# Hymba layer on eight cores: feed-forward splits at most four slots ahead, row steps of a block in front of the splits, last block in another order

## The chip, the cores and the metric

The kernel runs on the 8 cores of one Trainium2 chip, in one launch. Its time is the device time of the slowest core in microseconds, the median of three runs: 671.6 us (670.49 to 673.36). The cores exchange nothing; each reads all weights from HBM.

## The reference

One layer of a hybrid decoder on 512 tokens of width 2048, float32: an RMS norm, one combined projection, gated linear attention beside sliding-window attention, an output projection with a residual, then the part that the change touches, a feed-forward network with a convolution in its gate branch, and a last norm.

```python
def conv_ffn(x, w_gate, w_up, conv_w, conv_b, w_down):
    gte = x @ w_gate                              # 2048 -> 5632
    gp = jnp.pad(gte, ((0, 0), (CONV_WIDTH - 1, 0), (0, 0)))
    conv = conv_b
    for tap in range(CONV_WIDTH):                 # 3 taps over the tokens
        conv = conv + conv_w[tap] * gp[:, tap:tap + S]
    h = jax.nn.silu(conv) * (x @ w_up)
    return h @ w_down                             # 5632 -> 2048

h = h + conv_ffn(rms_norm(h, ffn_norm[l]), w_gate[l], w_up[l], conv_w[l], conv_b[l], w_down[l])
return rms_norm(h, final_norm)
```

## The kernel before

Each core owns 64 tokens, with 2 more in front of them for the convolution, and streams every weight through SBUF in slots of 1 MB (128 partitions, four column groups c of 512 floats). The slots are numbered w = 0 to 187. Slots below 56 are the projections and the attention; slots 56 to 187 are the feed-forward network, 132 in all. Its 5632 hidden columns are 11 blocks of 512. A block has 4 gate slots, 4 up slots and 4 down slots. The list `FFN` (line 61) gives the order: in blocks 1 to 9 the gate and up slots of block b are mixed with the down slots of block b - 1, so the first down slot of a block is used in position 5 of the next. In the last group, slots 172 to 183, the order is "gate up gate gate up gate up up down down down down", with the down slots of block 9, and slots 184 to 187 are the down slots of block 10.

**The ring of loads.** SP issues the loads in slot order, one DMA each (line 553). In the feed-forward part there are 12 places (`raw_own` x5, `sums`, `scored`, `decay`, `late` x2, `gated`, `mixed`), and the order of a group is 12 slots, so a load takes the place of the slot 12 before it. For a gate slot SP waits until PE has used it, for an up or a down slot until its split is done.

**The splits.** A gate slot is multiplied by PE as it lies (`DIRECT`, line 1396). The weights of up and down slots are first split into a high and a low part of type float32r: ACT writes the high part (`split_hi`, line 695), DVE the difference (`split_lo`, line 963), PE multiplies both (up: line 1406, down: line 1414). There are three whole buffers for them. `FREE_AFTER[q]` is the number of pieces that PE must have used before the buffer of piece q is free, and ACT waits for it in `split_hi`. A piece is a whole slot here, half a slot in slots 184 to 187. `SPLIT_AT[p]` lists the pieces that are split in step p of the programs of ACT and DVE: piece q in step max(FREE_AFTER[q], FRONT - 2, q - AHEAD), with AHEAD = 8. ACT and DVE go through the same steps s = 4w + c, and nothing but the waits of what they do ties them to PE's place.

**The row steps of a block b.** Let G be the block's last gate slot and U its last up slot (`LAST_OF`; `ended(w - n, kind)` is true in step w = G + n or U + n). In the order of the data:

- ACT copies the gate rows out of PSUM at G + 1 (`ffn_rows`, line 841), PE turns them at the end of slot G + 1 (`turn_gate`), DVE scales them into `gateT` at G + 2 (`gate_columns`, lines 1181 and 1182).
- ACT starts the convolution at G + 3 (`conv_start`, line 851), DVE adds two taps at G + 3 (`conv_taps`, line 1191), ACT applies SiLU at G + 4 (`conv_silu`, line 858), GpSimd multiplies by the norm's factor at G + 4 (`silu_scale`, line 650).
- ACT copies the up rows at U + 1 (line 843), PE turns them at the end of slot U + 1 (`turn_up`, line 1525).
- DVE multiplies both into `hidden` at U + 3 (line 1204), ACT writes its high part into `hiddenT` at U + 3 (`hidden_hi`, line 862), DVE its low part at U + 4 (`hidden_lo`, line 1208). The first down slot of the block waits for `hid_lo`.

In a step, `ffn_rows` stands ahead of the splits; `gate_columns`, `conv_start`, `conv_taps`, `conv_silu`, `hidden`, `hidden_hi` and `hidden_lo` stand behind them.

**The end.** GpSimd issues the copy of `fgain` (the last norm's gains, 0.5 MB) in step 180 of its program, behind `silu_scale(9)`, line 674. After the last down slots ACT and DVE add the halves (`y_low`, `y_sum`, line 1280), ACT squares them (line 870), GpSimd multiplies three quarters by `fgain` (line 679) and computes `rstd` (line 681), and two DMAs store the result.

Of the kernel before, what the change touches and what calls it, by code (L numbers as in the profile page):

```python
# [45 lines left out]
FB = DFF // NW  # L46
# [14 lines left out]
FFN = []  # L61
for _b in range(FB):
    _kinds = ("gate up gate up gate up gate up" if _b == 0 else
              "gate up gate gate up gate up up down down down down" if _b == FB - 1 else
              "gate up gate up gate down up down gate down up down").split()
    for _i, _kind in enumerate(_kinds):
        FFN.append((_kind, _b - (_kind == "down"), _kinds[:_i].count(_kind)))
FFN += [("down", FB - 1, _j) for _j in range(4)]
NSLOT = W_FFN + len(FFN)
LAST_OF = {(_kind, _b): W_FFN + _i for _i, (_kind, _b, _j) in enumerate(FFN) if _j == 3}  # L70
ENDS = {_w: _what for _what, _w in LAST_OF.items()}

# [10 lines left out]
def upto(w):  # L85

    return PIECE_AT.get((w, 0), len(PIECES))
# [39 lines left out]

FRONT = upto(W_SM)

AHEAD = 8  # L130
SPLIT_AT = [[q for q in range(FRONT, len(PIECES)) if q not in UNSPLIT and max(FREE_AFTER[q], FRONT - 2, q - AHEAD) == p] for p in range(len(PIECES))]


LOADS = []
# [56 lines left out]
def build(nc, xw, xt, xq_in, pos, wsm, ws, wa_in, wau_in, par_in, cst_in, sinks, final_norm, out):  # L191
# [492 lines left out]
    def _(act):  # L684
# [187 lines left out]
        for s in range(4 * NSLOT):  # L872
            w, c = s // 4, s % 4
            for kind in ("gate", "up"):
                if c == 0 and ended(w - 1, kind) is not None:
                    ffn_rows(kind, ended(w - 1, kind))
            for g in range(2):
                if s == S_MIXS[g] + 1:
                    mix_swa_hi(g)
                if s == 4 * (W_GG + 4 * g + 4) + 1:  # L880
                    gate_silu(g)
                if s == S_OSQ[g]:
                    gla_squares(g)
                if s == S_MIXG[g] + 1:
                    mix_gla_hi(g)
            for q in splits_at(s):
                split_hi(q)
            if s == 4 * W_SM + 2:
                act.wait_ge(cst_loaded, 16)
                rotary_sines()  # L890
            if s == S_SV:
                window_values()
            if s in S_Z:
                for h in range(2):
                    z_part(2 * S_Z.index(s) + h)
            if s in S_SQOUT:
                swa_rows(S_SQOUT.index(s))
            if s == S_SOFTPLUS[0]:
                softplus_exp()
            if s == S_SOFTPLUS[1]:  # L900
                softplus_log()
            if s == S_KHI:
                keys_hi()
            if s == S_QHI:
                queries_hi()
            if s == S_DECAY:
                decays()
            if s == S_SQT:
                swa_columns(0)
                swa_columns(1)  # L910
            if s == S_GQOUT:
                gq_out()
            for n in range(2):
                if s == S_A[n] + 1:
                    scores_hi(2 * n)
                    scores_hi(2 * n + 1)
            for j in range(4):
                if s == 4 * (W_XT + j + 1) + 1:
                    attended_hi(j)
            for i in range(2):  # L920
                for half in range(2):
                    if s == S_EXP[i][half]:
                        swa_exp(i, half)
                if s == S_EXP[i][1]:
                    swa_sink(i)
                if s == S_PT[i]:
                    swa_pT(i)
            for n in range(4):
                if s == 4 * (W_FFN - 2 + n):
                    u2_split_hi(n)  # L930
                    h_square(n)
            if c == 0 and ended(w - 3, "gate") is not None:
                conv_start(ended(w - 3, "gate"))
            if c == 0 and ended(w - 4, "gate") is not None:
                conv_silu(ended(w - 4, "gate"))
            if c == 0 and ended(w - 3, "up") is not None:
                hidden_hi(ended(w - 3, "up"))


        for n in range(4):  # L940
# [16 lines left out]
    def _(dve):  # L957
# [253 lines left out]
        for s in range(4 * NSLOT):  # L1211
# [14 lines left out]
            for g in range(2):  # L1226
                if s == S_MIXS[g] + 1:
                    mix_swa_lo(g)
                if s == S_OSQ[g] + 1 - g:
                    gla_ms(g)  # L1230
                if s == S_GATED[g]:
                    gla_gated(g)
                if s == S_MIXG[g] + 1:
                    mix_gla_lo(g)
            for q in splits_at(s):
                split_lo(q)
            if s == S_STAT:
# [22 lines left out]
            for i in range(2):  # L1260
# [4 lines left out]
                    swa_den(i)  # L1265
                if s == S_PV[i]:
                    swa_out(i)
            if c == 0 and ended(w - 2, "gate") is not None:
                gate_columns(ended(w - 2, "gate"))
            if c == 0 and ended(w - 3, "gate") is not None:  # L1270
                conv_taps(ended(w - 3, "gate"))
            if c == 0 and ended(w - 3, "up") is not None:
                hidden(ended(w - 3, "up"))
            if c == 0 and ended(w - 4, "up") is not None:
                hidden_lo(ended(w - 4, "up"))

        for n in range(4):
            col = slice(NW * n, NW * n + NW)
# [382 lines left out]
```

## Time and profile before

| what | value |
| --- | --- |
| median of 3 runs | 671.6 us (670.49 to 673.36) |
| the profiled execution's own time | 670.36 us |
| its span on the slowest core (core 6) | 668.6 us |
| spans of all cores | 664.9 to 668.6 us |
| granted TensorE clock, mean, core 6 | 0.928 |
| PE busy | 615.9 us, 92% |
| DVE, ACT, POOL busy | 387.0 us (58%), 343.6 us (51%), 106.6 us (16%) |
| DMA queue of SP | 200.07 MB, 88.2% of 16 engines' span |
| HBM read over the span | 301 GB/s |

The profile is one execution, read on its slowest core; times in it are counted from the span's start. A group of the page gives the busy time of the same instruction on all its slots; a timeline gives single instructions. Idle time of an engine counts only where that engine, or what it feeds, sets the end.

### The profile page before, as it was taken

Reading aid. Unit: us, or ns where it says so; the run is one execution under the profiler, and the core shown is the slowest. Engines: PE = TensorE matmul, PEld = TensorE weight load, DVE = VectorE, ACT = ScalarE, POOL = GpSimd, SP = SyncE. Lnnn points to the kernel's source line nnn. Section 1 sums busy time; section 2 is a strip of 40 time slices with the busy share of each in tenths; the row PEclk is TensorE's granted clock in tenths of the full one; section 3 lists DMA queues with packets and bytes.
Section 4 is the critical chain, followed back from the end, with each engine's and each line's share of the span. In section 5 each row is a group of like instructions: output and inputs, shape, how many; then the busy total and the mean of one; then the engine's idle time right before and its main releaser. Section 6 shows DMA issues by size and latency. Waiting matters only on the chain.

```text
span 668.6 us, 6553 instructions; the slowest of 8 cores (664.9 to 668.6 us)
## 1 busy us (share of the span) xinstructions
PE 615.9 (92%) x2488; PEld 380.6 (57%) x2488; DVE 387.0 (58%) x449; ACT 343.6 (51%) x399; POOL 106.6 (16%) x78
## 2 busy tenths in 40 slices
PE   3999999999999899999999969999899989989854
PEld 2788733348997464455565537555565547355633
DVE  2896214043788788455666555574655565463683
ACT  3752062053788767364665455454444445443564
POOL 1772215710001003100101010100101010100122
PEclk9999999999999999999999997888788888979877
DMA  8945388989999999899999999999999999999941
GB/s 222 333 158 209 125 291 289 307 278 322 333 320 301 328 310 346 287 331 345 344 345 344 325 338 349 343 343 334 338 345 342 347 339 333 342 344 344 311 166 32
DMA packets 28864, 201.96 MB, mean 302 GB/s; under 512 B 3294, under 2 KB 3550, under 8 KB 4894
## 3 DMA queue, kind: packets, MB, share of 16 engines
q1 hardware_dynamic: 28496, 200.07, 88.2%
q0 software_dynamic: 256, 1.20, 1.0%
q8 instruction: 20, 0.33, 0.2%
q10 hardware_dynamic: 80, 0.26, 0.2%
q14 instruction: 12, 0.10, 0.1%
HBM read 201.00 MB, written 0.52 MB: 301 GB/s over the span
## 4 chain that ended last, share of the span: by engine, by line
PE 56%; DMA 23%; DVE 7%; ACT 7%; issue 4%; POOL 2%; SPq 0%; POOLq 0%; ACTq 0%; DVEq 0%
DMA raw_sums<-ws 13%; PE ps L1396 12%; PE ps L1406 7%; PE ps L1414 6%; PE ps L1295 5%; PE ps L1297 5%; PE ps L1296 5%; DMA raw_late<-ws 5%; PE ps L1344 4%; PE ps L1356 4%; DVE wlo L963 4%; DMA raw_scored<-ws 4%; ACT whi L695 3%; PE ps L1350 2%; DMA raw_own<-ws 2%
## 5 line engine op out<-in xcount | busy, mean ns | idle before, releaser
L1396 PE MATMUL ps<-raw_own,query_rows 128*66 128x512 f32 x248 | 121.8, 637 | 0.0
L963 DVE TENSOR_TENSOR wlo<-raw_own,whi 128x1024 fp32r<-128x1024 f32 (+2 forms) x52 | 77.7, 1510 | 38.4 <-ACT whi L695 38.1
L695 ACT ACTIVATE whi<-raw_own 128x1024 fp32r<-128x1024 f32 (+2 forms) x52 | 63.9, 1247 | 37.8 <-PE ps L1297 21.2
L650 POOL TENSOR_TENSOR silu<-silu,rstd_bcast 128x256 f32<-128x256 f32 x11 | 27.5, 2498 | 345.6 <-ACT silu L858 345.6
L1396 PEld LDWEIGHTS ps<-raw_own,query_rows 128*66 128x66 f32 x248 | 35.4, 147 | 63.1 <-issue 60.2
L1414 PE MATMUL ps<-whi,hiddenT 128*128 128x512 f32 x120 | 55.2, 460 | 14.7 <-DVE hiddenT L1208 14.3
L1406 PE MATMUL ps<-whi,ub 128*128 128x512 f32 x116 | 56.4, 486 | 0.0
L1414 PE MATMUL ps<-wlo,hiddenT 128*128 128x512 f32 x120 | 50.8, 424 | 0.0
L1406 PE MATMUL ps<-wlo,ub 128*128 128x512 f32 x116 | 48.4, 417 | 0.0
L963 DVE TENSOR_TENSOR wlo<-raw_late,whi 128x2048 fp32r<-128x2048 f32 x15 | 34.3, 2290 | 19.9 <-ACT whi L695 19.9
L1295 PE MATMUL ps<-uT_hi,whi 128*128 128x512 f32 (+1 forms) x96 | 35.0, 364 | 11.2 <-DVE wlo L963 11.2
L695 ACT ACTIVATE whi<-raw_late 128x2048 fp32r<-128x2048 f32 x15 | 28.6, 1913 | 27.4 <-PE ps L1414 21.5
L1414 PEld LDWEIGHTS ps<-whi,hiddenT 128*128 128x128 f32 x120 | 25.2, 210 | 26.9 <-DVE wlo_extra L963 13.7
L1396 PE MATMUL ps<-raw_gated,query_rows 128*66 128x512 f32 x80 | 39.1, 634 | 0.0
L1414 PE MATMUL ps<-whi_extra,hiddenT 128*128 128x512 f32 x56 | 27.4, 490 | 8.9 <-DVE hiddenT L1208 6.4
L1296 PE MATMUL ps<-uT_hi,wlo 128*128 128x512 f32 (+1 forms) x96 | 34.5, 359 | 0.0
L1297 PE MATMUL ps<-uT_lo,whi 128*128 128x512 f32 (+1 forms) x96 | 34.4, 358 | 0.0
L1406 PEld LDWEIGHTS ps<-whi,ub 128*128 128x128 f32 x116 | 24.2, 208 | 9.8 <-issue 5.4
L1406 PE MATMUL ps<-whi_extra,ub 128*128 128x512 f32 x60 | 29.5, 492 | 0.0
L1414 PEld LDWEIGHTS ps<-wlo,hiddenT 128*128 128x128 f32 x120 | 25.2, 210 | 6.9 <-issue 2.2
L1406 PEld LDWEIGHTS ps<-wlo,ub 128*128 128x128 f32 x116 | 24.0, 207 | 8.7 <-issue 4.4
L963 DVE TENSOR_TENSOR wlo<-raw_scored,whi 128x2048 fp32r<-128x2048 f32 (+1 forms) x8 | 16.2, 2023 | 21.6 <-ACT whi L695 21.6
(287 smaller groups left out, 1275.7 us busy)
## 6 DMA issues: line engine op xcount, KB each, us to landing
raw_own<-ws SPq DMA_DIRECT2D x84, 1024.0 KB, 17.0
raw_late<-ws SPq DMA_DIRECT2D x24, 1024.0 KB, 27.1
raw_decay<-ws SPq DMA_DIRECT2D x14, 1024.0 KB, 28.5
raw_sums<-ws SPq DMA_DIRECT2D x13, 1024.0 KB, 25.3
raw_scored<-ws SPq DMA_DIRECT2D x13, 1024.0 KB, 26.9
raw_gated<-ws SPq DMA_DIRECT2D x12, 1024.0 KB, 24.8
raw_mixed<-ws SPq DMA_DIRECT2D x10, 1024.0 KB, 27.4
raw_early<-ws SPq DMA_DIRECT2D x5, 1024.0 KB, 6.6
```

The costliest lines, as they stand in the source:

```text
L650: pool.tensor_tensor(sg[:, :, :], sg[:, :, :], rB2[:, 0:OWN].rearrange("p (o t) -> p o t", o=1) .broadcast_to([P, 4, OWN]), ALU.mult).then ...
L695: act.activation(piece(whi, p), piece(raw, p), ACT.Copy).then_inc(hi_done, 1)
L963: dve.tensor_tensor(piece(wlo, p), piece(raw, p), piece(whi, p).bitcast(F32), ALU.subtract).then_inc(lo_done, 1)
L1295: pe.matmul(dst, a[0], b[0], start=first, stop=False, skip_group_check=True)
L1296: pe.matmul(dst, a[1], b[0], start=False, stop=False, skip_group_check=True)
L1297: return pe.matmul(dst, a[0], b[1], start=False, stop=last, skip_group_check=True)
L1344: ins = pe.matmul(ps[7 - g][0:Q, :], uf[:, kt, :], unsplit(w, c), start=kt == 0, stop=kt == KT - 1, skip_group_check=True)
L1350: ins = pe.matmul(ps[0][0:Q, :], uf[:, kt, :], unsplit(w, c), start=kt == 0, stop=kt == KT - 1, skip_group_check=True)
L1356: ins = pe.matmul(ps[5 - g][0:Q, :], uf[:, kt, :], unsplit(w, c), start=kt == 0, stop=kt == KT - 1, skip_group_check=True)
L1396: ins = pe.matmul(ps[0][0:Q, :], uf[:, kt, :], unsplit(w, c), start=first, stop=last, skip_group_check=True)
L1406: ins = pe.matmul(ps[1][:, :], ub[:, kt, :], part, start=first and n == 0, stop=last and n == 1, skip_group_check=True)
L1414: ins = pe.matmul(ps[4 + j][:, :], hT[:, b % 2, c, :], part, start=b == 0 and c == 0 and n == 0, stop=b == FB - 1 and c == QC - 1 and n == ...
```

## The change

The change has five parts.

- `AHEAD_WHOLE = 4`: a whole feed-forward piece q (slots 56 to 183) is split in step max(FREE_AFTER[q], FRONT - 2, q - 4). Outside the last group this moves the splits of slots 61, 63, 65, 67 and of each first down slot (69, 81, 93 and so on) to one step later; in the last group those of slots 176, 178 and 179, by one, two and one steps. All other pieces keep their step.
- `HIDDEN_AT`: `hidden`, `hidden_hi` and `hidden_lo` all stand in step max(U + 2, G + 5). In blocks 1 to 9 that is U + 3, so `hidden` and `hidden_hi` keep their step and `hidden_lo` comes one earlier. In block 0 it is U + 4. In the last block it is U + 2, slot 182.
- `hidden` and `gate_columns` on DVE and `conv_silu` on ACT stand ahead of the splits of their step.
- `conv_start` comes at G + 2 in place of G + 3, behind the splits.
- In the last group the last up slot and the first down slot change places: slot 179 is down(9, 0), slot 180 is the last up slot. The host lays out the weights in the order of `FFN`.

```diff
@@ -61,7 +61,7 @@
-              "gate up gate gate up gate up up down down down down" if _b == FB - 1 else
+              "gate up gate gate up gate up down up down down down" if _b == FB - 1 else
@@ -69,6 +69,8 @@
+HIDDEN_AT = {max(LAST_OF["up", _b] + 2, LAST_OF["gate", _b] + 5): _b for _b in range(FB)}
@@ -127,8 +129,15 @@
-AHEAD = 8
-SPLIT_AT = [[q for q in range(FRONT, len(PIECES)) if q not in UNSPLIT and max(FREE_AFTER[q], FRONT - 2, q - AHEAD) == p] for p in range(len(PIECES))]
+AHEAD, AHEAD_WHOLE = 8, 4
+
+def first_at(q):
+    return max(FREE_AFTER[q], FRONT - 2, q - (AHEAD_WHOLE if upto(W_FFN) <= q < upto(LAST) else AHEAD))
+
+SPLIT_AT = [[q for q in range(FRONT, len(PIECES)) if q not in UNSPLIT and first_at(q) == p] for p in range(len(PIECES))]
@@ -874,6 +883,8 @@ ACT, ahead of the splits
+            if c == 0 and ended(w - 4, "gate") is not None:
+                conv_silu(ended(w - 4, "gate"))
@@ -929,12 +940,10 @@ ACT, behind the splits
-            if c == 0 and ended(w - 3, "gate") is not None:
-                conv_start(ended(w - 3, "gate"))
-            if c == 0 and ended(w - 4, "gate") is not None:
-                conv_silu(ended(w - 4, "gate"))
-            if c == 0 and ended(w - 3, "up") is not None:
-                hidden_hi(ended(w - 3, "up"))
+            if c == 0 and w in HIDDEN_AT:
+                hidden_hi(HIDDEN_AT[w])
+            if c == 0 and ended(w - 2, "gate") is not None:
+                conv_start(ended(w - 2, "gate"))
@@ -1232,6 +1241,10 @@ DVE, ahead of the splits
+            if c == 0 and w in HIDDEN_AT:
+                hidden(HIDDEN_AT[w])
+            if c == 0 and ended(w - 2, "gate") is not None:
+                gate_columns(ended(w - 2, "gate"))
@@ -1265,14 +1278,10 @@ DVE, behind the splits
-            if c == 0 and ended(w - 2, "gate") is not None:
-                gate_columns(ended(w - 2, "gate"))
             if c == 0 and ended(w - 3, "gate") is not None:
                 conv_taps(ended(w - 3, "gate"))
-            if c == 0 and ended(w - 3, "up") is not None:
-                hidden(ended(w - 3, "up"))
-            if c == 0 and ended(w - 4, "up") is not None:
-                hidden_lo(ended(w - 4, "up"))
+            if c == 0 and w in HIDDEN_AT:
+                hidden_lo(HIDDEN_AT[w])
```

## Rows read from the trace of the kernel before

**Rows 1.** The page: DMA share in 40 slices, and a row of its DMA issues.

```profile
DMA  8945388989999999899999999999999999999941
...
raw_late<-ws SPq DMA_DIRECT2D x24, 1024.0 KB, 27.1
```

**Rows 2.** Stretches: stretch, length, busy PE, PEld, DVE, ACT, POOL, clock, DMA share, GB/s.

```profile
267.00:270.00 3.00, 3.00 (x12) 1.81 (x11) 1.90 (x3) 1.22 (x6) 2.61 (x2) 1.00 0.22 90
300.00:400.00 100.00, 94.92 (x336) 53.28 (x334) 61.79 (x59) 54.64 (x49) 7.13 (x3) 0.99 1.00 341
400.00:625.00 225.00, 213.41 (x663) 124.35 (x664) 124.75 (x120) 107.83 (x97) 15.39 (x7) 0.83 1.00 342
625.00:634.00 9.00, 7.04 (x31) 5.58 (x30) 7.44 (x6) 4.72 (x5) 0.00 (x0) 0.81 0.99 270
634.00:640.00 6.00, 3.56 (x12) 2.58 (x12) 3.99 (x10) 5.05 (x7) 0.00 (x0) 0.82 1.01 395
646.00:649.00 3.00, 0.00 (x0) 0.00 (x0) 2.05 (x2) 3.00 (x4) 0.00 (x0) 0.84 0.01 3
```

**Rows 3.** Timeline of SP's DMA issues: start, us, engine, line, operation.

```profile
257.68 0.47 SPq L553 DMA_DIRECT2D raw_mixed<-ws  x1
267.89 0.33 SPq L553 DMA_DIRECT2D raw_own<-ws  x1
```

**Rows 4.** PE's waits over the span: total, times, longest.

```profile
PE ps L1414 <- DVE hiddenT L1208: 20.7, 7, 5.4
```

**Rows 5.** Timelines of DVE, ACT and PE around 400 us; idle time before, in brackets.

```profile
388.62 1.77 DVE L1191 SCALAR_TENSOR_TENSOR conv<-gateT,params,conv 128x64 f32<-128x64 f32 x8
400.73 0.42 DVE L1208 TENSOR_TENSOR hiddenT<-hidden,hiddenT 128x256 fp32r<-128x256 f32 x1
...
390.90 1.92 ACT L695 ACTIVATE whi<-raw_sums 128x2048 fp32r<-128x2048 f32 x1 [3.19 <-DMA raw_sums<-ws]
...
401.29 0.77 PE L1414 MATMUL ps<-whi,hiddenT 128*128 128x512 f32 x1 [5.22 <-DVE hiddenT L1208]
```

**Rows 6.** The chain that ended last: start, us, what.

```profile
301.36 1.83 PE ps L1414 x8
...
600.56 33.44 DMA raw_late<-ws
...
657.85 3.75 POOL y_low L679 x3
```

**Rows 7.** PE's timeline in slots 182, 184 and 187.

```profile
638.32 0.79 PE L1414 MATMUL ps<-whi_extra,hiddenT 128*128 128x512 f32 x1 [2.44 <-DVE wlo_extra L963]
...
649.79 0.77 PE L1414 MATMUL ps<-whi,hiddenT 128*128 128x512 f32 x1 [5.44 <-DVE hiddenT L1208]
...
653.34 0.63 PE L1414 MATMUL ps<-whi_extra,hiddenT 128*128 128x512 f32 x1
...
659.31 0.39 PE L1414 MATMUL ps<-wlo,hiddenT 128*128 128x512 f32 x1
```

**Rows 8.** Timelines of ACT and DVE in the last block.

```profile
637.16 1.89 ACT L695 ACTIVATE whi<-raw_decay 128x2048 fp32r<-128x2048 f32 x1
...
638.18 1.77 DVE L1191 SCALAR_TENSOR_TENSOR conv<-gateT,params,conv 128x64 f32<-128x64 f32 x8
639.87 2.29 DVE L963 TENSOR_TENSOR wlo<-raw_decay,whi 128x2048 fp32r<-128x2048 f32 x1
642.07 2.35 DVE L963 TENSOR_TENSOR wlo<-raw_own,whi 128x1024 fp32r<-128x1024 f32 x2
```

**Rows 9.** Timeline of GpSimd: multiplies of blocks 0 and 10, fgain, rstd.

```profile
296.52 1.05 POOL L650 TENSOR_TENSOR silu<-silu,rstd_bcast 128x256 f32<-128x256 f32 x1 [25.53 <-ACT silu L858]
...
622.57 0.61 POOL L674 DMA_DIRECT2D fgain<-final_norm  x1 [0.30 <-POOL silu L650]
640.49 4.52 POOL L650 TENSOR_TENSOR silu<-silu,rstd_bcast 128x256 f32<-128x256 f32 x1 [17.31 <-ACT silu L858]
...
662.24 0.57 POOL L681 TENSOR_TENSOR rstd<-ms,mhalf 64x1 f32<-64x1 f32 x1 [0.64 <-DVE ms L1283]
```

## The prediction

> **What bounds the kernel now.** I read the page's slices first. PE is busy for 92% of the span, but the DMA row shows 9 in every slice of the second half until it drops to 4 and 1 at the end [rows 1]. So the next view is the table of stretches. From 300 to 625 us the DMA share is 1.00 at about 341 GB/s, while PE is busy for 95% of it, at a granted clock of 0.99 and then 0.83 [rows 2]. PE has room and the transfers have none. The only stretch of the feed-forward part in which the DMA engines are idle is 267 to 270 us, share 0.22 [rows 2]: SP issued a load at 257.68 and the next one at 267.89 [rows 3], because that one takes the place of gate slot 56, which PE was reading until then. After it 119 loads follow one another. From 270 to about 640 us the time is that of the weight transfers, whatever PE waits for.
>
> The waits of PE say what the change is about: 20.7 us in 7 waits of line 1414 for `hiddenT` [rows 4]. One of them, 5.22 us at 401.29, shows the pattern [rows 5]. ACT stood 3.19 us in front of the split of 390.90, for its load, and took SiLU, which comes behind that split in program order, only then; DVE then wrote the low half of the same piece, `hidden` after the GpSimd multiply, the low half of yet another slot, and `hiddenT` at 400.73. The row steps are late because they queue behind splits whose loads have not landed.
>
> The end is different. The loads have landed by 646, where 3 GB/s are left [rows 2]. The chain there [rows 6] starts with the landing of load 182 at 634.0 (600.56 + 33.44), not with the last load: its split, the taps of block 10, SiLU, the GpSimd multiply until 645.0 [rows 9], `hidden`, two slots' splits, `hiddenT` at 649.6, PE's last four slots until 659.7 [rows 7], and the closing chain to 668.6. PE idles 5.44 us in front of 649.79 [rows 7]. That is the one place where a saved wait is a saved microsecond.
>
> **The change, part by part.**
>
> *Row steps ahead of the splits and conv_start one slot earlier, blocks 0 to 9.* Nothing is added or removed; the same instructions run in another order. In the block of [rows 5] `gate_columns` would run before its split, `conv_start` one split earlier, the taps at 388.62 as now (they still stand behind a split on DVE), SiLU at their end, 390.4, and not behind the split of 390.90, the multiply at once after it, and `hiddenT` at about 396, behind the low half of slot 105, in place of 401.1. PE's wait there goes from 5.22 to under 1 us. Summed over the blocks at most 20.7 - 5.4 = 15.3 us of PE idle time goes. On the path it is worth 0: the cover is the transfers with their share of 1.00 [rows 2]. PE merely follows the loads more closely. If that cover were gone, it would be worth up to those 15.3 us.
>
> *Splits at most four slots ahead.* Outside the last block the split of each block's first down slot moves, one step later, and those of slots 61, 63, 65 and 67. The waits for free buffers are the same, so a split only changes its place in the queue by a step, and its place in the ring comes free at most one slot's PE time later. SP waits for that. A load takes a median of 27.1 us from issue to landing [rows 1], at 3.1 us of transfer each (1.05 MB at 341 GB/s), so 8 or 9 are queued and a few us later cost nothing. At slots 61 to 67 the queue is shorter. Cost 0, bounds 0 and +2.3, the loss of the one dry stretch (3 us at a share of 0.22, [rows 2]).
>
> *The up and the down slot swapped in the last block.* Down(9,0) comes at slot 179 and the last up slot at 180, so its rows come one slot later. `ffn_rows("up")` then stands behind the high split of load 182 on ACT, which ends at 635.9, and PE turns the up rows at 636.5. PE waits there, but now it waits for the low half of 182 until 638.32 anyway [rows 7]. Cost 0.
>
> *The last block's chain* is what counts. With load 182 landing at 634.0 as now: high split to 635.9, low to 638.2, taps from 638.18 to 639.95 [rows 8], SiLU at 640.0. Unchanged, since the taps of block 10 still stand behind the low split of 182. Then the order acts in both directions. Against the change: the high split of 183 stands behind SiLU, 640.4 to 642.3 and not from 637.16, and its low half starts at 642.3 and not at 639.87 [rows 8]. For it: `hidden` runs at 644.5 (now 645.1, behind the multiply, 640.49 + 4.52 [rows 9]) and `hiddenT` behind one slot's splits in place of two, 644.9 + 2.3 + 0.4 = 647.6 in place of 649.6. PE starts slot 183 at 644.6, after a wait, so at half clock like the slot of 649.79, which took until 653.34 [rows 7], and ends it at 648.1. Slot 184 follows with no wait, at full clock in 1.83 [rows 6], until 650.0 and not 653.3. From there the splits lead: the low half of 185 to 650.0, of 186 to 652.4, of 187 to 654.8, then the last half slot, 0.9: PE ends at 655.8, not 659.7. The first `y_sum` lets GpSimd start its three multiplies at 655.55, not 657.85; they take 3.75 [rows 6] and end at 659.3; the last `rstd` starts there, not at 662.24 [rows 9]. Gain 2.8 us.
>
> *fgain.* GpSimd issues the copy of `fgain` behind its multiply for block 9, at 622.57 [rows 9]. A dip follows: 270 GB/s in the 9 us from 625, then 395 [rows 2]. The missing 71 x 9 = 640 KB are 1.9 us. Load 182, where the chain starts, lands inside that dip. In the changed kernel SiLU of block 9 stands ahead of the splits of step 172, near 608, so the copy would be issued near 611 and its dip be over when 182 lands. The last load does not come sooner, but 182 does, by 0 to 1.9 us; I take 1.5, nearer the upper end, since the dip is 9 us long and the copy moves by 11. Loads 183 to 187 are needed one by one until 648 and have all landed by 646 [rows 2], so the whole chain moves with 182. Sum: 2.8 + 1.5 = 4.3 us.
>
> Of the multiply itself: it took 1.05 us at 296.52 and 4.52 at 640.49, where it ended 0.6 after the last of the DVE splits beside it (642.07 + 2.35) [rows 8, 9]. The Trainium skill, "SBUF — State Buffer", section "SBUF: two separate sides", has GpSimd and a DVE instruction with two SBUF inputs take one pair of ports by an exclusive lock; the trace agrees. By it the multiply of the last block takes 1.05 in the new order, as DVE is idle until 642.3; were it 4.52 in any case, `hidden` would come at 645.0 and the gain be 0.5 smaller.
>
> **The rivals.**
> 1. Load 182 does not land sooner: the dip has another cause. For it: the 395 GB/s behind it, which may be other cores being through. Gain 2.8: 668.8.
> 2. No change: the closing chain and half-clock slots take the gain back. For it: the taps stay behind the same split, and four splits in a row follow them. 671.6.
> 3. PE is the bound from 400 us, where the clock is lower. Against it: a DMA share of 1.00 throughout [rows 2]. It would give between 4.3 and 4.3 + 15.3: 652 to 667, middle 660.
> 4. Slower: the DMA queue runs dry once in some blocks, because SP, which issues in order, stands before the place of the first down slot, whose split moved back. The price is that of the dry stretch at 267, 3 x 0.78 = 2.3 us [rows 2]; in four blocks 9.4 - 4.3 = +5.1: 676.7. It decides once a place comes free later by more than the queue is deep, 27.1 us [rows 1]. Against it: the step is one slot.
>
> **How the numbers follow.** The profiled execution took 670.36 us for a span of 668.6; the median of the runs is 671.6, 1.2 above it. The gain is taken off the median: 671.6 - 4.3 = 667.3. Chances: forecast 0.50, rival 1 0.18, rival 2 0.14, rival 3 0.08, rival 4 0.10. A measurement of this kernel tells about 0.5% (3.4 us) from no change, so the border is 668.2. Of the forecast 0.42 lies below it and 0.08 above; rival 3 lies below. Faster 0.42 + 0.08 = 0.50, same 0.08 + 0.18 + 0.14 = 0.40, slower 0.10. The range leaves out rivals 3 and 4 (0.18 together). Its low end, 663.5, has the full 1.9 for the landing, the 1.2 by which a run can lie nearer the profiled one, and the 2.3 of the dry stretch; its high end, 672.0, is rival 2 with 0.4 of spread.
>
> **What would show it.** Right: stretches from 300 to 620 with a share of 1.00 and the same GB/s; PE's waits for `hiddenT` nearly gone though the time moves by a few us only; `fgain` issued near 611 and the dip there; load 182 landing near 632.5; `hiddenT` of block 10 near 646 and no idle time in front of slot 184. Wrong: the last loads landing over 2 us from 646, a stretch after 270 with a share under 0.95, or PE waiting as long for the low halves of 183 to 187 as it did for `hiddenT`.

## The result, and the profile after

| what | before | changed |
| --- | --- | --- |
| median of 12 runs each, taken in turns on one chip | 672.35 us | 669.25 us |
| ratio to before, 95% interval | 1 | 0.9956 (0.994 to 0.9971) |
| profiled execution: time, span of the slowest core | 670.36, 668.6 us | 669.02, 667.2 us |
| spans, mean of the 8 cores | 666.5 us | 664.4 us |
| PE busy, slowest core | 615.9 us | 594.8 us |
| granted clock, mean, slowest core | 0.928 | 0.978 |

The change takes 3.1 us off, 0.44% by the ratio: inside the forecast's range, on the "within 0.5%" side of the border, 2 us above the predicted 667.3. In some executions of a kernel the cores of one die, sometimes of both, show a lower clock and the time is some per cent longer (one of the 12 of the kernel before, 709.87 us; without it 672.25): every ratio below leaves such executions out, and so do the medians of the second table. The slowest core of the changed kernel is core 7. Its page first: the DMA share in 40 slices, the multiply on GpSimd, the turning of the up rows, a DMA issue.

```profile
DMA  8946389989998999899999999999999999999961
...
L659 POOL TENSOR_TENSOR silu<-silu,rstd_bcast 128x256 f32<-128x256 f32 x11 | 8.0, 730 | 361.2 <-ACT silu L867 361.2
...
L1534 PE MATMUL ps<-consts,up_rows 128*128 128x64 f32 x88 | 11.9, 279 | 20.6 <-ACT up_rows L852 20.6
...
raw_late<-ws SPq DMA_DIRECT2D x24, 1024.0 KB, 31.6
```

The stretches, columns as in [rows 2]:

```profile
267.00:270.00 3.00, 3.00 (x13) 1.68 (x12) 1.65 (x2) 2.68 (x4) 0.96 (x2) 1.00 0.37 156
300.00:400.00 100.00, 96.91 (x336) 53.74 (x335) 65.86 (x63) 55.49 (x50) 2.20 (x3) 0.98 1.00 340
400.00:625.00 225.00, 189.87 (x654) 106.26 (x653) 122.38 (x118) 106.33 (x95) 4.99 (x7) 0.97 1.00 339
...
616.00:622.00 6.00, 6.00 (x15) 2.01 (x14) 3.05 (x3) 1.05 (x2) 0.00 (x0) 1.00 1.02 265
622.00:628.00 6.00, 5.35 (x18) 2.33 (x16) 2.29 (x1) 3.77 (x2) 0.00 (x0) 1.00 1.01 401
...
646.00:649.00 3.00, 3.00 (x8) 2.35 (x9) 3.00 (x5) 2.31 (x3) 0.00 (x0) 0.50 0.06 27
```

PE's waits over the span, columns as in [rows 4]:

```profile
PE ps L1534 <- ACT up_rows L852: 20.6, 7, 3.4
...
PE ps L1317 <- ACT gate_rows L850: 15.0, 7, 2.9
...
PE ps L1423 <- DVE wlo L972: 6.2, 3, 4.2
```

The waits for `hiddenT`, 20.7 us in [rows 4], have gone to nothing; no such row is left. In their place PE waits in front of its two short turns, 35.6 us together; its idle time over the span has not shrunk but grown, from 52.7 to 72.4 us (span less busy time). From 300 to 625 us the DMA share is 1.00 at 339 to 340 GB/s, as in [rows 2], while PE went from 213.4 to 189.9 us of busy time in the 225 us from 400: it had more idle time and a higher granted clock (0.97, before 0.83), and the loads took as long as ever. The dip beside `fgain` has moved from 625:634 to 616:622 with the copy, and its catching up (401 GB/s) with it.

The end, in the timelines of PE, ACT, DVE and GpSimd; they answer to [rows 7 to 9]:

```profile
639.50 0.50 PE L1423 MATMUL ps<-whi_extra,hiddenT 128*128 128x512 f32 x1 [0.25 <-DVE wlo_extra L972]
...
645.76 0.80 PE L1423 MATMUL ps<-whi,hiddenT 128*128 128x512 f32 x1 [4.16 <-DVE wlo L972]
...
649.34 0.63 PE L1423 MATMUL ps<-whi,hiddenT 128*128 128x512 f32 x1
...
652.34 0.39 PE L1423 MATMUL ps<-whi_extra,hiddenT 128*128 128x512 f32 x1
...
657.56 0.39 PE L1423 MATMUL ps<-wlo,hiddenT 128*128 128x512 f32 x1
...
635.21 1.91 ACT L704 ACTIVATE whi_extra<-raw_late 128x2048 fp32r<-128x2048 f32 x1
...
641.49 1.89 ACT L704 ACTIVATE whi<-raw_decay 128x2048 fp32r<-128x2048 f32 x1
...
637.15 2.29 DVE L972 TENSOR_TENSOR wlo_extra<-raw_late,whi_extra 128x2048 fp32r<-128x2048 f32 x1 [0.91 <-ACT whi_extra L704]
639.36 1.78 DVE L1200 SCALAR_TENSOR_TENSOR conv<-gateT,params,conv 128x64 f32<-128x64 f32 x8
...
643.42 2.29 DVE L972 TENSOR_TENSOR wlo<-raw_decay,whi 128x2048 fp32r<-128x2048 f32 x1 [2.28 <-ACT whi L704]
...
648.23 0.42 DVE L1217 TENSOR_TENSOR hiddenT<-hidden,hiddenT 128x256 fp32r<-128x256 f32 x1
...
612.52 0.61 POOL L683 DMA_DIRECT2D fgain<-final_norm  x1 [0.29 <-POOL silu L659]
641.68 0.72 POOL L659 TENSOR_TENSOR silu<-silu,rstd_bcast 128x256 f32<-128x256 f32 x1 [28.55 <-ACT silu L867]
...
660.88 0.57 POOL L690 TENSOR_TENSOR rstd<-ms,mhalf 64x1 f32<-64x1 f32 x1 [0.34 <-DVE ms L1292]
```

And the chain that ended last, around the last four slots:

```profile
641.49 1.90 ACT whi L704
...
643.42 2.30 DVE wlo L972
...
645.76 6.75 PE ps L1423 x16
...
652.60 1.07 ACT whi L704
...
653.69 2.36 DVE wlo L972 x2
...
656.81 3.73 POOL y_low L688 x3
```

PE no longer idles in front of slot 184 (649.34 has no wait; 5.44 us in [rows 7]); it idles 4.16 in front of slot 183, for a low half whose high half (641.49) now stands behind SiLU. The wait sits one slot earlier and is 1.3 us shorter, and all after it comes sooner. Stretches of slots 183 and 184, columns as in [rows 2]:

```profile
645.76:649.34 3.58, 3.58 (x8) 2.84 (x9) 3.58 (x5) 2.31 (x3) 0.00 (x0) 0.50 0.06 25
649.34:652.34 3.00, 3.00 (x10) 2.38 (x8) 3.00 (x4) 2.00 (x2) 0.00 (x0) 0.59 0.03 5
```

**One number per kernel.** Since transfers bound the kernel until about 646 us, I read each run as two pieces: when the last load (187) landed, that is when its semaphore was full, and how long after that PE's last matmul ended ("tail"). Both are means over the 8 cores of the profiled execution, worked out from the landings and PE's timeline. "Stream" runs from the first count that load 68, the first whose issue follows the dry stretch, gave its semaphore to the landing of load 187. "182" is how long before load 187 load 182 landed, and "copy" how long before the landing of load 182 GpSimd issued the copy of `fgain`. The ratio is against the kernel before on the same chip in the same session; it is not the quotient of the two medians, which for after_again would be 0.9971. Three sessions on three chips had medians of 684.86, 676.32 and 671.37 us for the kernel before, so times compare within a session only. In brackets behind a median stands the number of executions that it is of.

| kernel | session | stream | copy | 182 | tail (least, most) | median us | ratio (95%) |
| --- | --- | --- | --- | --- | --- | --- | --- |
| before | | 372.8 | 10.4 | 13.5 | 12.1 (10.9, 13.7) | 672.25 (11) | 1 |
| changed | | 374.1 | 22.6 | 14.6 | 8.1 (6.9, 9.1) | 669.25 (12) | 0.9956 (0.994, 0.9971) |
| tail_only | 1 | 373.7 | 15.5 | 14.9 | 8.4 (7.6, 8.9) | 679.98 (12) | 0.9946 (0.9919, 0.9972) |
| upstream_only | 1 | 375.3 | 13.4 | 14.5 | 11.4 (10.5, 13.5) | 684.21 (10) | 1.0 (0.997, 1.003) |
| before_fgain_early | 1 | 374.0 | 160.6 | 15.1 | 12.2 (10.8, 15.6) | 684.85 (12) | 0.9991 (0.9967, 1.0016) |
| after_fgain_late | 1 | 374.3 | 6.9 | 15.1 | 9.0 (7.9, 10.6) | 682.75 (12) | 0.9965 (0.9942, 0.9988) |
| after_again | 2 | 377.6 | 23.0 | 14.3 | 8.2 (7.0, 9.1) | 674.33 (12) | 0.9957 (0.9932, 0.9982) |
| after_taps | 2 | 378.0 | 23.2 | 14.8 | 4.8 (4.7, 5.5) | 669.32 (5) | 0.989 (0.9851, 0.9928) |
| after_taps_hidden | 2 | 378.9 | 23.1 | 14.6 | 4.9 (4.7, 5.9) | 671.32 (4) | 0.9912 (0.9879, 0.9945) |
| after_old_order | 2 | 376.4 | 22.7 | 14.4 | 7.9 (6.9, 8.7) | 674.35 (12) | 0.9959 (0.9935, 0.9983) |
| before_again | 3 | 373.6 | 10.4 | 14.0 | 12.6 (11.7, 13.5) | 671.51 (8) | 1.0003 (0.9991, 1.0015) |
| after_pe_light | 3 | 373.8 | 23.0 | 14.5 | 10.3 (8.1, 11.6) | 668.84 (9) | 0.9956 (0.9936, 0.9975) |
| after_four_short | 3 | 364.3 | 22.2 | 14.2 | 9.4 (8.0, 12.1) | 663.37 (4) | 0.99 (0.987, 0.993) |
| after_ahead8 | 3 | 373.1 | 13.2 | 14.7 | 8.8 (8.0, 10.0) | 667.59 (4) | 0.9947 (0.9932, 0.9961) |

The tail is 4.0 us shorter in the changed kernel; the stream is not shorter, but 1.3 us longer in this pair of profiles, so that the cores' mean span fell by 2.1 us only. The 3.1 us come from the tail. The runs below ask which part did it, and what bounds the rest.

### The profile page after: what moved, and what is told of

Same layout as the page of the kernel before. It is cut to its first block, busy times and chain, and to the rows that moved or that the text cites. A ratio compares the mean times of both kernels' runs of the same rounds, so it can differ in the third digit from the quotient of the medians.

```text
span 667.2 us, 6553 instructions; the slowest of 8 cores (660.7 to 667.2 us)
## 1 busy us (share of the span) xinstructions
PE 594.8 (89%) x2488; PEld 362.9 (54%) x2488; DVE 387.7 (58%) x449; ACT 343.5 (51%) x399; POOL 87.1 (13%) x78
## 4 chain that ended last, share of the span: by engine, by line
PE 55%; DMA 27%; ACT 7%; DVE 5%; issue 4%; POOL 1%; SPq 0%; POOLq 0%; ACTq 0%
PE ps L1405 13%; DMA raw_scored<-ws 12%; DMA raw_mixed<-ws 9%; DMA raw_own<-ws 6%; PE ps L1415 5%; PE ps L1304 5%; PE ps L1306 5%; PE ps L1305 5%; PE ps L1423 5%; PE ps L1353 4%; PE ps L1365 4%; ACT whi L704 3%; PE ps L1359 2%; DVE wlo L972 2%; ACT whi_extra L704 1%
## 5 line engine op out<-in xcount | busy, mean ns | idle before, releaser
L1423 PE MATMUL ps<-whi,hiddenT 128*128 128x512 f32 x116 | 51.0, 440 | 7.7 <-DVE wlo L972 6.2
L659 POOL TENSOR_TENSOR silu<-silu,rstd_bcast 128x256 f32<-128x256 f32 x11 | 8.0, 730 | 361.2 <-ACT silu L867 361.2
L1415 PE MATMUL ps<-whi,ub 128*128 128x512 f32 x120 | 54.0, 450 | 0.6 <-DVE wlo L972 0.6
L1423 PE MATMUL ps<-wlo,hiddenT 128*128 128x512 f32 x116 | 46.9, 405 | 0.0
L1405 PE MATMUL ps<-raw_gated,query_rows 128*66 128x512 f32 x80 | 35.9, 592 | 0.0
L1534 PE MATMUL ps<-consts,up_rows 128*128 128x64 f32 x88 | 11.9, 279 | 20.6 <-ACT up_rows L852 20.6
L972 DVE TENSOR_TENSOR wlo<-raw_decay,whi 128x2048 fp32r<-128x2048 f32 (+1 forms) x12 | 24.3, 2024 | 9.0 <-ACT whi L704 9.0
L972 DVE TENSOR_TENSOR wlo<-raw_mixed,whi 128x2048 fp32r<-128x2048 f32 x6 | 13.8, 2293 | 25.0 <-ACT whi L704 25.0
L1415 PEld LDWEIGHTS ps<-whi,ub 128*128 128x128 f32 x120 | 22.6, 188 | 10.3 <-issue 4.4
L972 DVE TENSOR_TENSOR wlo_extra<-raw_late,whi_extra 128x2048 fp32r<-128x2048 f32 x8 | 18.3, 2292 | 16.3 <-ACT whi_extra L704 16.3
L1304 PEld LDWEIGHTS ps<-uT_hi,whi 128*128 128x128 f32 x96 | 18.4, 192 | 17.0 <-DVE wlo L972 13.3
```

The source lines that it names most:

```text
L972: dve.tensor_tensor(piece(wlo, p), piece(raw, p), piece(whi, p).bitcast(F32), ALU.subtract).then_inc(lo_done, 1)
L1304: pe.matmul(dst, a[0], b[0], start=first, stop=False, skip_group_check=True)
L1405: ins = pe.matmul(ps[0][0:Q, :], uf[:, kt, :], unsplit(w, c), start=first, stop=last, skip_group_check=True)
L1415: ins = pe.matmul(ps[1][:, :], ub[:, kt, :], part, start=first and n == 0, stop=last and n == 1, skip_group_check=True)
L1423: ins = pe.matmul(ps[4 + j][:, :], hT[:, b % 2, c, :], part, start=b == 0 and c == 0 and n == 0, stop=b == FB - 1 and c == QC - 1 and n == ...
L1534: ins = pe.matmul(ps[3][:, OWN * f:OWN * f + OWN], usb[:, b % 2, P * f:P * f + P], pair_sum, start=True, stop=True)
```

## The experiments

**Which part pays.** `tail_only` gives the new steps and the 4-ahead limit to the last block and its slots alone.

```diff
+NEWB = {FB - 1}
...
-    return max(FREE_AFTER[q], FRONT - 2, q - (AHEAD_WHOLE if upto(W_FFN) <= q < upto(LAST) else AHEAD))
+    return max(FREE_AFTER[q], FRONT - 2, q - (AHEAD_WHOLE if upto(NSLOT - 16) <= q < upto(LAST) else AHEAD))
...
-            if c == 0 and ended(w - 4, "gate") is not None:
+            if c == 0 and ended(w - 4, "gate") in NEWB:
```

`NEWB` holds the blocks that get the new steps; the other moved row steps are tied to it in the same way.

> The new steps, the new order of slots and the later splits for block 10 and slots 172 to 187 alone; blocks 0 to 9 and the copy of fgain as in the kernel before. Theory (transfers set the time to about 646 us, the tail is the chain of the last block): the gain without the fgain part, 2.8 us of the forecast, so 0.9958 of the kernel before (0.994 to 0.998), PE's last matmul about 9 to 10 us after the last landing and not 12. Rival (PE's waits in blocks 0 to 9 are what counted): 0.999 to 1.000, and PE's end as far behind the last landing as before.

`upstream_only` is the other half: `NEWB = set(range(FB - 1))`, the limit below slot 172, the old order of the last group.

> The new steps and later splits for blocks 0 to 9 and slots up to 171; the last group as in the kernel before. The copy of fgain moves with it to about 612 us. Theory: the waits of PE change place and the time falls by no more than the fgain part, 0 to 1.9 us: 0.9985 (0.997 to 1.000). Rival (upstream waits counted): the whole gain of the changed kernel, 0.9956.

Measured: 0.9946 and 1.0. The tails, 8.4 and 11.4 us, fall to the same sides; the 8.4 is below the 9 to 10 that I expected. PE's waits and the last block's in tail_only (core 7, the waits and PE's timeline):

```profile
PE ps L1433 <- DVE hiddenT L1223: 9.2, 4, 4.2
...
656.13 0.80 PE L1433 MATMUL ps<-whi,hiddenT 128*128 128x512 f32 x1 [4.16 <-DVE wlo L978]
```

and in upstream_only (core 7):

```profile
PE ps L1544 <- ACT up_rows L854: 11.0, 4, 3.5
PE ps L1433 <- DVE hiddenT L1223: 5.5, 1, 5.5
...
665.63 0.76 PE L1433 MATMUL ps<-whi,hiddenT 128*128 128x512 f32 x1 [5.47 <-DVE hiddenT L1223]
```

tail_only keeps waits for `hiddenT` upstream and has the whole gain. upstream_only has none of them left but the one in front of slot 184, which stays at 5.47, and gains nothing. The row steps of blocks 0 to 9 are worth nothing, within the 0.3% of its interval. The dry stretch is no worse either (share 0.37 in the changed kernel, 0.22 in [rows 2]).

One thing went otherwise than I expected: the place of the copy of `fgain`. It was to stay in tail_only and to move to about 612 us in upstream_only. Counted back from the landing of load 182 it went out 15.5 us ahead in tail_only and 13.4 in upstream_only, against 10.4 in the kernel before and 22.6 in the changed one. So the two runs part the last block from the others, but not the copy from either. The moves of the last block's row steps were not run one by one; the timelines of DVE show the one that was forecast, a `hiddenT` that stands behind one slot's splits in place of two.

**The copy of fgain.** In the kernel before, the copy alone goes early (484.18 in core 2), far from the end:

```diff
-            if s == 4 * (NSLOT - 8):
+            if s == 4 * (NSLOT - 60):
```

> The kernel before with the copy of fgain issued in GpSimd's step 128 in place of 180, far ahead of the last loads; nothing else. Theory as forecast: load 182 lands 1.5 us sooner against the last load and the chain with it: 0.9978 (0.997 to 0.999). Rival 1 (the dip has another cause, or the end does not follow load 182): 1.000, and a dip stays near 625 us.

And in the changed kernel it alone goes late. It was meant to come where the kernel before has it, 10.4 us ahead of the landing of load 182, but it hangs on PE's place, and PE was later there (on the chip of session 1): it came 4.0 to 9.8 us ahead of that landing, 6.9 in the mean.

```diff
-                slots_used(pool, W_FFN)
+                slots_used(pool, W_FFN + 121)
                 pool.dma_start(fgain
```

> The changed kernel with the copy of fgain held back until PE has used slot 176 (near 623 us), where the kernel before has it. Theory as forecast: 1.5 us is given back, 0.998 of the kernel before, load 182 lands later against the last load. Rival 1: the same time as the changed kernel, 0.9956.

Measured: 0.9991 and 0.9965. In after_fgain_late, core 6, the copy is issued at 642.24 and the dip follows it again:

```profile
640.00:646.00 6.00, 6.00 (x17) 2.77 (x16) 4.09 (x2) 2.00 (x2) 0.61 (x1) 0.81 0.99 320
646.00:652.00 6.00, 6.00 (x28) 4.87 (x26) 2.49 (x4) 4.44 (x7) 0.00 (x0) 0.86 1.01 266
652.00:658.00 6.00, 5.36 (x26) 3.89 (x24) 4.25 (x10) 2.43 (x4) 0.33 (x1) 1.00 0.99 403
```

So the dip is the copy's, three times over: it went with it to 616 and to 646. In the mean of the 8 cores of the kernel before the rate is 284 GB/s from 4 to 6 us behind the issue, 235 to 8, 281 to 10, and then about 415 until 14 us; in the other kernels it has the same shape. In before_fgain_early, core 2, the dip is gone from the end:

```profile
634.00:640.00 6.00, 6.00 (x17) 2.83 (x16) 2.71 (x2) 2.85 (x4) 2.46 (x1) 0.81 1.00 352
640.00:646.00 6.00, 6.00 (x17) 2.77 (x16) 4.83 (x3) 2.96 (x3) 0.00 (x0) 0.81 0.99 340
646.00:652.00 6.00, 6.00 (x32) 5.15 (x30) 3.15 (x4) 4.80 (x5) 0.00 (x0) 0.81 1.02 351
```

and load 182 lands 15.1 us ahead of the last load there, 13.5 to 14.0 in the two profiles of the kernel before. But the tail stays (12.2), and the time, 0.9991, can't be told from 1. ACT's timeline of that core shows what stood in the way:

```profile
646.74 1.92 ACT L695 ACTIVATE whi<-raw_late 128x2048 fp32r<-128x2048 f32 x1 [1.57 <-PE ps L1406]
649.12 0.60 ACT L843 ACTIVATE up_rows<-ps 128x512 f32<-128x512 f32 x1 [0.47 <-PE ps L1406]
649.61 1.90 ACT L695 ACTIVATE whi_extra<-raw_late 128x2048 fp32r<-128x2048 f32 x1
```

Load 182 had landed at 644.9, and its split, the third row, ran at 649.61: ACT waited for PE, first for a buffer for 181 and then for the up rows, before it came to it. Over the 8 cores the split of 182 started 2.1 us behind the landing. So in that run the landing is not what came last. But the profile of the before kernel that the prediction read has 0.1 us in that place, and the changed kernel 0.2 and 0.3: there PE is not in the way. The granted clock of session 1 was lower (0.87 to 0.90 over the span in these two kernels, before 0.92 to 0.94), and PE later at that point.

The other run missed what was expected of it: load 182 did not land later against the last load (15.1 us ahead, 14.6 in the changed kernel), because six of the eight cores had the copy too late for that. In cores 2 and 7, where it came 9.8 and 9.6 us ahead, the lead is 13.8 and 13.1; in cores 1, 3 and 6, where it came 4.0 to 5.1 ahead, it is 16.2 to 17.4. That fits the shape of the dip: at 10 us behind the issue the stream has lost the most and has not yet caught up. The split of 182 waits 2.3 us there too, and the tail is 9.0.

By the times nothing is decided. The interval of before_fgain_early, 0.9967 to 1.0016, holds the forecast's 0.9978 as well as 1, and that of after_fgain_late, 0.9942 to 0.9988, holds 0.998 as well as 0.9956. The best hint is upstream_only, with a lead of 14.5 us and a split of 182 only 0.4 behind the landing: its tail is 11.4, 0.7 us less than the kernel before, and its time is the same within 0.3%. So what the copy's place is worth lies between 0 and about 1 us and stays open.

What moved the copy in the changed kernel are two parts together. These are its issues in tail_only (core 7), upstream_only (core 7) and after_ahead8 (core 2; it has the new steps and the limit of eight, see below):

```profile
628.52 0.61 POOL L685 DMA_DIRECT2D fgain<-final_norm  x1 [0.29 <-POOL silu L661]
...
635.84 0.61 POOL L685 DMA_DIRECT2D fgain<-final_norm  x1 [0.29 <-POOL silu L661]
...
619.16 0.61 POOL L683 DMA_DIRECT2D fgain<-final_norm  x1 [0.29 <-POOL silu L659]
```

The new place of SiLU of block 9 alone brings it to 13.4 and 13.2 us ahead of the landing of load 182 (upstream_only, after_ahead8), the limit of four alone to 15.5 (tail_only), both to 22.6. With a limit of eight the split of slot 176 stands in step 171, in front of that SiLU: in after_ahead8 it runs at 611.62 and SiLU at 617.59, in the changed kernel SiLU runs at 610.94 and that split at 614.73.

**The order of the last group.** `after_again` is the changed kernel once more; `after_old_order` is it with `"gate up gate gate up gate up up down down down down"`.

> The changed kernel itself, as the reference of this series. Both theories: 0.9956 of the kernel before, inside 0.994 to 0.9971; PE's last matmul 8 us after the last landing (mean of the cores).

> The changed kernel with the old order of the last group (last up slot at 179, first down slot at 180), all else new. hidden stays in step 182. Theory: the swap is worth nothing, 0.9956 of the kernel before like the changed kernel (0.994 to 0.998), up_rows no longer behind the split of 182. Rival: the swap is part of the gain, since the up rows turned later no longer stand in the way, or because the splits of 179 and 180 change kind; then 0.998.

Measured: 0.9957 and 0.9959, tails of 8.2 and 7.9 us. The swap is worth nothing that the tail shows; the two intervals, 0.25% to either side, would not tell the rival's 0.998 apart, the tails do.

**What the last block still waits for.** The taps of block 10 stand behind the low half of slot 182, in the changed kernel as before. `after_taps` moves them in front:

```diff
             if c == 0 and ended(w - 2, "gate") is not None:
                 gate_columns(ended(w - 2, "gate"))
+            if c == 0 and ended(w - 3, "gate") == FB - 1:
+                conv_taps(FB - 1)
...
-            if c == 0 and ended(w - 3, "gate") is not None:
+            if c == 0 and ended(w - 3, "gate") not in (None, FB - 1):
```

> The changed kernel with the taps of block 10 on DVE ahead of the low split of slot 182. Theory (the tail is the chain of block 10, and it is held by that split): taps 4 us sooner, the high split of 183 at its landing and no longer behind SiLU, PE's last matmul 4.5 to 5 us after the last landing in place of 8; 0.995 of the changed kernel, 0.9905 of the kernel before. Rival (the last splits, not the chain of block 10, set PE's end): no difference from the changed kernel.

`after_taps_hidden` has this and lets `hidden`, `hidden_hi` and `hidden_lo` of block 10 come one step earlier:

```diff
-HIDDEN_AT = {max(LAST_OF["up", _b] + 2, LAST_OF["gate", _b] + 5): _b for _b in range(FB)}
+HIDDEN_AT = {max(LAST_OF["up", _b] + 2, LAST_OF["gate", _b] + 5) - (_b == FB - 1): _b for _b in range(FB)}
```

> As after_taps, and hidden, its high and its low part for block 10 one step earlier (slot 181). Theory: with the taps early the splits of 184 to 187 follow their landings, so this adds at most 0.5 us to after_taps: 0.990 of the kernel before. Rival (hidden's place is what holds PE): another 2 us, 0.987.

Measured: 0.989 (0.9851 to 0.9928) and 0.9912, tails of 4.8 and 4.9 us. The first beats both kernels, the changed one by 4.5 us in the same session by the ratios (5.0 by the medians, with five executions), of which the tail shows 3.4. Timelines of DVE, PE and ACT in core 6 of after_taps:

```profile
639.52 1.77 DVE L1200 SCALAR_TENSOR_TENSOR conv<-gateT,params,conv 128x64 f32<-128x64 f32 x8
641.21 2.29 DVE L972 TENSOR_TENSOR wlo_extra<-raw_late,whi_extra 128x2048 fp32r<-128x2048 f32 x1
...
649.32 0.47 PE L1425 MATMUL ps<-whi,hiddenT 128*128 128x512 f32 x1 [0.91 <-DVE hiddenT L1217]
...
652.89 2.01 ACT L704 ACTIVATE whi<-raw_own 128x1024 fp32r<-128x1024 f32 x2 [0.44 <-DMA raw_own<-ws]
```

The taps run while ACT writes the high half, PE waits 0.94 us at most from slot 182 on (0.91 in front of slot 184), and the split of the very last load waits for its load: the transfers are now the bound up to their end, and `hidden` sooner has nothing left to give. The 4.8 us are the last piece's way through ACT, DVE and PE.

**What bounds the rest.** `before_again` sets the noise. `after_pe_light` leaves out the low part of the weights for three of four column groups of the up and down slots below 172, 228 of PE's 2488 recorded matmuls, all from those slots.

```diff
+        def light(w, c):
+            return w < NSLOT - 16 and c < QC - 1
...
-                        for n, part in enumerate(weight(w, c)):
+                        for n, part in enumerate(weight(w, c)[:1 if light(w, c) else 2]):
```

> The kernel before as a run of its own, for its profile beside the three others. Both theories: 1.000; PE's last matmul 12 us after the last landing; the stretch from the first landing of load 68 to the last landing of load 187 as long as in the others whose loads are whole.

> The changed kernel without the multiplications by the low part of the weights in column groups 0 to 2 of the up and down slots 57 to 171 (left out of the computation); loads, splits and row steps all there. PE has some 0.7 us a slot less to do in 74 slots, over 50 us in all. Theory (the transfers are the bound from 270 us on): the time of the changed kernel within 0.3%, 0.9956 of the kernel before (0.992 to 0.998). Rival 3 (PE bounds the stretch with the lower clock): 0.98 or less.

Measured: 1.0003 and 0.9956, the latter the same as the changed kernel. Stretches of core 3:

```profile
300.00:400.00 100.00, 91.76 (x261) 45.64 (x261) 64.41 (x62) 56.28 (x49) 2.19 (x3) 0.83 1.00 340
400.00:500.00 100.00, 82.89 (x224) 43.38 (x223) 54.59 (x48) 48.11 (x43) 1.46 (x2) 0.74 1.00 340
```

From 300 to 400 us PE has 261 matmuls in place of 336, nearly a quarter less, and the GB/s are the same: PE is not the bound. Its busy time hardly fell, because the granted clock did. The split of load 182 starts 2.1 us behind the landing in the mean of its cores, and the tail is 10.3. The other direction is on record too: in before_fgain_early PE is busy for 97% of the 225 us from 400, at a granted clock of 0.82, and the stream is as long as elsewhere (374.0).

`after_four_short` takes transfers away: the four gate loads of block 5 bring one column group of four, 3.1 MB less.

```diff
+            elif n in DIRECT and n >= W_FFN and ffn_at(n)[1] == 5:
+                sp.dma_start(to[:, 0:NW], ws[n - 8][:, 0:NW]).then_inc(raw_loaded[RING[d]], 16)
```

> The changed kernel with the four gate loads of block 5 cut to their first column group, a quarter of the bytes (the rest of each slot is multiplied with what lay there). 3.1 MB fewer in all. Theory: 4 x 0.75 x 3.1 us = 9.2 us less, 0.982 of the kernel before. Rival 3: PE does the same work, so at most 3 us less, 0.991 to 0.9956.

Measured: the stream is 364.3 us, 8.8 less than in after_ahead8 of the same session, and the mean of the cores' spans in the profiled execution is 655.8 us, against 664.3 there: 8.5 less, the time of 3.1 MB at 340 GB/s being 9.3. Over the four executions of each, the mean span is 6.7 less (657.4, 664.1). The time, that of the slowest core, fell by 4.2 us only (663.37, 667.59): the ratio is 0.99, and the 0.982 that was expected lies outside its interval, 0.987 to 0.993. The number is nearer to rival 3's, but rival 3 allowed the cores 3 us at most. The cores spread more, from 651.2 to 659.4 in the profiled execution, from 661.9 to 666.5 in after_ahead8. That the stream and the mean core follow the bytes is shown; why the slowest core gains only half of it is not.

`after_ahead8` is the changed kernel with `AHEAD, AHEAD_WHOLE = 8, 8`.

> The changed kernel with the splits again up to eight slots ahead (AHEAD_WHOLE = 8), the row steps in their new places. Theory: the limit of four is worth nothing, or at most 1 us where the split of slot 179 stands a step earlier in front of the rows of block 9: 0.9956 to 0.997 of the kernel before, PE's last matmul 8 us after the last landing. Rival (the limit is part of the gain): 0.998, and PE waits for hiddenT again in the blocks.

Measured: 0.9947 (0.9932 to 0.9961), tail 8.8 us, and no wait for `hiddenT`. The rival's 0.998 is out: the limit of four costs nothing and gives nothing in the time. It does move the copy of `fgain`, by 9.4 us against the landing of load 182, as told above.

## Why the prediction came out as it did

- *Transfers bound the kernel from 270 us; row steps upstream are worth 0.* Right. A share of 1.00 and the same GB/s before, after, with PE's work cut (after_pe_light) and with the upstream half alone (upstream_only 1.0). Loads taken away shorten the stream by 8.8 us of their 9.3, and the cores' mean span by 6.7 to 8.5, though the slowest core by 4.2 only. Rival 3, PE as the bound, is out. The side reckoning on PE missed: its idle time was not cut by up to 15.3 us, it grew by 19.7, in front of `up_rows` and `gate_rows`, at a higher granted clock. On the path that was worth nothing, as forecast.
- *The 4-ahead limit and the swap cost 0.* Right (after_ahead8, after_old_order), but the limit had an effect that the step did not name: the larger part of what moved the copy of `fgain`. Rival 4, a queue that runs dry, did not come: in stretches of 10 us from 280 to 640 in core 7 the share is 0.98 to 1.02 throughout.
- *The last block's chain, 2.8 us.* Right in sum, for the most part right in its pieces. From the landing of load 182 (635.2 in core 7, where its split starts) I count: PE at slot 183 after 10.6 us (predicted 644.6 - 634.0 = 10.6), GpSimd's first closing multiply after 21.6 (predicted 21.55), the end of the span after 32.0 us, where the kernel before needed 668.6 - 634.0 = 34.6. That is 2.6 against the 2.8. The tail shrank by 4.0 in the mean of the cores, where 3.9 was predicted. One piece was too short: slot 184 did not run at full clock in 1.83 us but took 3.0 (649.34 to 652.34), most of it at half clock, granted 0.59 in the mean. The last split waited for PE to free the buffer (652.60 in the chain) and PE ended 22.8 us behind the landing, not 21.8. The closing chain gave most of it back: 9.2 us from PE's end to the span's, before 8.9, where a loss of 1.1 was predicted. So that 2.6 and 2.8 agree so well is in part two misses that cancel.
- *fgain, 1.5 us.* This is the term that was sized too high. The copy went out at 612.52, near the 611 foreseen, and the dip with it, though not by SiLU's new place alone: that brought it from 10.4 to 13.4 us ahead of the landing of load 182, and only with the limit of four to 22.6. But load 182 landed at 632.5 in the mean of the cores, where it was 631.8 before; sooner only against the last load, 14.6 us ahead of it and not 13.5, so by 1.1 us at most (14.3 against 14.0 in the two repeats). The prediction took the upper part of the range 0 to 1.9 and then let "the whole chain move with 182". The runs that move the copy alone do not tell 0 from 1.5 us by their times, and in both the split of 182 came over 2 us behind the landing, as ACT stood behind PE. Between 0 and 1.1 it stays open.
- *Sum.* 4.3 predicted, 3.1 measured (1.9 to 4.0 by the interval of the ratio): the 2.8 of rival 1 is the nearer number, though for a reason other than rival 1 gave, since the dip is the copy's and moved with it. Rival 2, no change, is out by the interval.
- *GpSimd's lock.* The multiply took 0.72 us at 641.68, beside a DVE that was idle until 643.42, against 4.52 in [rows 9] beside two splits; the mean of all eleven is 730 ns. This is what the Trainium skill, "SBUF — State Buffer", section "SBUF: two separate sides", has: a DVE instruction with two SBUF inputs and a GpSimd one that reads SBUF shut each other out. The measured 0.72 is even below the 1.05 that I took from block 0. It was off the bound in ten of the eleven blocks, and hidden behind the low half of 183 in the last.

## What to carry to other kernels

Where transfers are the bound, split the time into the landing of the last load and the tail behind it, and value an edit behind the stream by the tail: 15 us of PE's waits for `hiddenT` went away upstream for nothing (others came in their place), 4 us in the last block were the whole gain, and one further step of eight short DVE instructions moved ahead of a split took 3.4 more off the tail. Before a sooner landing is booked as gain, look what the instruction behind it would wait for next; here, at a lower clock, it was a buffer that PE still held. The aim for a tail is the way of the last piece alone, here 4.8 us. And see that a run moves only what it says: in three of these a small copy was not where I meant it to be.

## What the hardware showed that I had not expected

- **Less work for PE, lower clock.** In the changed kernel PE has the same matmuls and more idle time from 400 to 625 us, and the granted clock is 0.97 (0.83 before). In after_pe_light nearly a quarter of the matmuls is left out, and it is 0.74 from 400 to 500. In after_ahead8 it is 0.89 from 400 to 500 and 0.81 from 500 to 600, with waits in the same places, 16.9 us in front of the two turns and not 35.6. I have no rule that fits all of them, and in a transfer-bound kernel none of it moved the time.
- **A small copy takes more from the stream than its bytes, for a while.** `fgain` is 0.5 MB, 1.5 us at 340 GB/s, yet the rate stands at 265 to 270 GB/s for 6 to 9 us, with a DMA share of 0.99 to 1.02, and at about 400 for some 6 us behind it. In the kernel before it lands 11.7 us behind its issue. The stream up to the last load is as long with the copy early (374.0) as late (374.3).
- **Half clock after a wait of 4.16 us.** PE's slots behind it took 3.6 and 3.0 us (645.76 to 652.34), at a granted clock of 0.50, that is 1.2 GHz, in the first and 0.59 in the second, where a slot at full clock takes 1.83 [rows 6]. The 5.44 us wait of the kernel before had that price behind it too, and the 0.91 us of after_taps had none: its stretch from 648 to 655 us is granted 1.00. In between it is mixed. In core 7 of the changed kernel the clock is 0.50 from 423.1 to 426.5, behind a wait of 3.3 us in front of 421.8, and 1.00 from 459 to 462, behind one of 3.25 us in front of 458.7.
